# A threshold search by bits: where a finished pair's last steps stand among the counts of the other pairs

### Which function is being tuned?

```python
rel = jax.nn.relu(jnp.einsum('bqhd,bsd->bqhs', qib, kif))
iscore = jnp.einsum('bqhs,bqh->bqs', rel, wib * w_scale)
iscore = jnp.where(visible[None], iscore, -jnp.inf)
_, idx = lax.top_k(iscore, k_sel)           # k_sel = 256, L = 2048
...
logits = jnp.einsum('bqhd,bqkd->bhqk', qb, kg) * a_scale
p = jax.nn.softmax(jnp.where(valid[:, None], logits, -jnp.inf), axis=-1)
o = jnp.einsum('bhqk,bqkd->bqhd', p, vg)
```

### What was edited?

The slot in which a pair's last bit is counted used to be followed at once by both posts and both signs of that pair, with the picks two and three slots later. Now the posts are put two slots behind, the signs three, the picks four and five; so the count of the next pair stands ahead of the posts, and that of the pair after it ahead of the signs. The second edit keeps the rule that brings late steps forward when an attention tile ends to the two kinds `or` and `of` that it was for.

```diff
         def put_late(now, tiles=()):
             for item in sorted(late, key=lambda it: it[0]):
-                if item[0] <= now or item[1][1] in tiles and item[1][0] != "pick":
+                if item[0] <= now or item[1][0] in ("or", "of") and item[1][1] in tiles:
                     order.append(item[1])
                     late.remove(item)
...
                     order.append(("bit", k, 31 - i))
                     if i == 31:
-                        order += [("post", k, 0), ("post", k, 1), ("sg", k, 0), ("sg", k, 1)]
-                        late += [(slots + 2, ("pick", k, 0)), (slots + 3, ("pick", k, 1))]
+                        late += [(slots + d, (what, k, g)) for d, what, g in ((2, "post", 0), (2, "post", 1), (3, "sg", 0), (3, "sg", 1), (4, "pick", 0), (5, "pick", 1))]
                 slots += 1
                 put_late(slots)
```

### What does the profiler show before the change?

The page is one execution under the profiler, slowest core; times in us unless marked ns, Lnnn a source line. Parts: engine busy times, 40 slices in busy tenths (PEclk is TensorE's granted clock), DMA queues, the critical chain, the costliest instruction groups (busy, mean ns, idle before and its releaser), DMA issues. The chain is left out here.

```text
span 1797.5 us, 20327 instructions; the slowest of 8 cores (1788.8 to 1797.5 us)
## 1 busy us (share of the span) xinstructions
PE 1162.6 (65%) x5515; PEld 471.4 (26%) x5515; DVE 950.4 (53%) x1434; ACT 801.5 (45%) x1214; POOL 358.0 (20%) x1056
## 2 busy tenths in 40 slices
PE   2523558722100065465564549999879999999999
PEld 1212224300000011111110104444434444444444
DVE  2887827677998886868655533433531111111111
ACT  3632125557787597888785642221541110011100
POOL 0001020023454443535464300000001000000000
PEclk9766558855555587677776679999999999999999
DMA  7250430000000000000005308001995947334022
GB/s 162 70 94 14 75 78 1 1 0 7 6 1 0 1 1 7 7 7 7 7 13 84 53 25 118 1 1 40 260 235 81 134 74 150 105 47 71 1 71 94
DMA packets 90489, 98.97 MB, mean 55 GB/s; under 512 B 31796, under 2 KB 69720, under 8 KB 90360
## 3 DMA queue, kind: packets, MB, share of 16 engines
q0 software_dynamic: 42384, 41.69, 16.4%
q1 hardware_dynamic: 43680, 55.69, 10.8%
q10 hardware_dynamic: 4312, 0.28, 0.2%
HBM read 116.85 MB, written 21.10 MB: 77 GB/s over the span
## 5 line engine op out<-in xcount | busy, mean ns | idle before, releaser
L1241 DVE TENSOR_SCALAR_CACHE_REDUCE arena<-arena 128x1664 uint8<-128x1664 f32 (+6 forms) x224 | 316.0, 1411 | 109.5 <-POOL arena L1196 81.7
L1125 ACT ACTIVATE arena<-arena 128x1792 int8<-128x1792 f32 (+6 forms) x224 | 304.5, 1360 | 93.9 <-POOL arena L1196 86.7
L1193 POOL TENSOR_SCALAR arena<-arena 128x1 int32<-128x1 f32 x434 | 176.6, 413 | 262.0 <-DVE arena L1241 129.7
L1067 PE MATMUL psall<-arena 64*128 64x512 bf16 (+3 forms) x76 | 39.8, 524 | 268.6 <-ACT arena L1110 267.6
L1569 ACT ACTIVATE arena<-psall 128x512 f32<-128x512 f32 x88 | 52.6, 598 | 325.2 <-PE psall L1550 325.2
L1579 DVE TENSOR_TENSOR arena<-arena,psall 128x512 bf16<-128x512 f32 x88 | 60.5, 688 | 248.4 <-ACT arena L1569 248.4
L1548 PE MATMUL psall<-arena 128*128 128x512 bf16 x704 | 168.0, 382 | 0.0
L1550 PE MATMUL psall<-arena 128*128 128x512 bf16 x704 | 166.3, 379 | 0.0
L1097 PE MATMUL psall<-arena 128*128 128x512 bf16 x136 | 63.9, 470 | 150.6 <-ACT arena L1132 130.3
L1561 PE MATMUL psall<-arena 128*128 128x512 bf16 x704 | 152.3, 379 | 3.7 <-DVE arena L1579 3.7
L1132 ACT ACTIVATE arena<-psall 128x1024 bf16<-128x1024 f32 x136 | 138.4, 1023 | 14.6 <-PE psall L1089 14.2
(11 more groups left out here) (254 smaller groups left out, 1835.4 us busy)
## 6 DMA issues: line engine op xcount, KB each, us to landing
arena<-x SPq DMA_DIRECT2D x32, 512.0 KB, 11.2
arena<-w_ffn_gate POOLq DMA_DIRECT2D x10, 1024.0 KB, 10.9
arena<-w_ffn_up POOLq DMA_DIRECT2D x10, 1024.0 KB, 16.4
x_scratch<-arena SPq DMA_DIRECT2D x16, 512.0 KB, 15.4
arena<-x_scratch SPq DMA_DIRECT2D x32, 256.0 KB, 3.5
y<-arena SPq DMA_DIRECT2D x32, 256.0 KB, 2.4
arena<-w_ffn_down POOLq DMA_DIRECT2D x2, 2816.0 KB, 28.9
arena<-w_in POOLq DMA_DIRECT2D x4, 1024.0 KB, 16.5
```

Of the source, the lines that this page charges most:

```text
L1125: e.activation(out=junk_a[ca.n % 2][:, 0:width(qt)], in_=isc[qt], func=AF.Sign, bias=bias, accum_out=cnt[b][:, 1:2]).then_inc(ca.sem, ca.u ...
L1193: e.tensor_scalar(out=drop[b][:, g:g + 1], in0=cnt[b][:, g:g + 1], scalar1=off[g], scalar2=DNF[b][:, g, j:j + 1], op0=ALU.is_lt, op1=ALU.m ...
L1241: e.tensor_scalar(out=junk_d[:, 0:width(qt)], in0=isc[qt], scalar1=thr, scalar2=None, op0=ALU.is_ge, op1=ALU.add, accum_out=cnt[b][:, 0:1] ...
```

### How fast was the old version?

| what | value |
|---|---|
| time, median of 3 runs | 1800.42 us (1798.3 to 1800.59) |
| the profiled execution's own time | 1799.13 us |
| its span on the slowest core | 1797.5 us |
| TensorE busy | 1162.6 us, 65% |
| VectorE busy | 950.4 us, 53% |
| ScalarE busy | 801.5 us, 45% |
| GpSimd busy | 358.0 us, 20% |
| the counts on VectorE (L1241), 224 of them | 316.0 us, 1411 ns each |
| the counts on ScalarE (L1125), 224 of them | 304.5 us, 1360 ns each |

### What was expected?

The stretch from 575 to 1050 us was taken as bound by the round of counts and GpSimd steps plus stops forced by the fixed order; about 2.2 us for each of six pairs, some 13 us, gives 1787 us, range 1777 to 1798.

### Faster or slower?

Change in run time: -0.79%.

The changed kernel takes 1784.74 us (median; 1784.24 to 1787.10) where the kernel before, timed beside it, takes 1799.36 us: the ratio is 0.9921, with a 95% interval from 0.9904 to 0.9939, so about 14.2 us (0.0079 x 1800) are gained. The forecast was 1787 us. Ratios in this document leave out executions in which the cores of a die ran at a lower clock, so a plain median can stand apart from its ratio.

A forecast was written before the change was run, and what follows sets the result against it.

The forecast's parts named there:

- VectorE's stop as a price: At each pair's end VectorE waits at the post for the final threshold: 22.5 us over six pairs, at most 3.75 per pair.
- one count would cover most of VectorE's wait: At a pair's end, one other count ahead of the posts, 1.4 us on average, covers most of VectorE's wait.
- ScalarE's stop as a price: At each pair's end ScalarE waits at the signs for the posts: 30.9 us, at most 5.2 us per pair saved.
- The picks' cost taken as unchanged: During picks a pair of GpSimd steps takes 4.82 us and next candidates are late, before and after alike.
- The way to the other side: Later picks make TensorE and ScalarE wait for the following pair's mask; outweighing by 1 us per pair gives about 1807 us; slower 0.11.

### Why was the prediction right, and where it was not?

**The main cause is the place of the posts.** They used to follow a pair's last count at once, so VectorE stood until GpSimd had made the final threshold, with the next pair's count ready behind them in the fixed order. Behind that one count, VectorE's wait there fell from 23.9 to 14.3 us, and GpSimd serves the count's step during the post. With the posts alone put back, the changed kernel's ratio to the kernel before went from 0.9921 to 0.9972: 9.2 of the 14.2 us gained (0.0051 x 1800; the two intervals leave some 3.7 us either way).

**VectorE's stop as a price: right, its size in part by luck.** The forecast took at most 3.75 us per pair for VectorE and settled on 2.2 us for six pairs, 13 us in all. The intervals between the pairs' final thresholds shrank by 2.8, 1.9, 2.1, 1.8 and 2.2 us, then by 0.4; the last pair gave 1.5 us more behind its threshold. But the posts' share of that is 9.2 us, and the other 5.0 us are what moving signs and picks without the posts gained (ratio 0.9972). The forecast also held that one count would cover most of VectorE's wait. It took off 9.6 of 23.9 us, 1.4 us for each of seven pairs, which is one count's length (1.41 us on average), and 14.3 us stayed.

**ScalarE's stop as a price: wrong.** The forecast named ScalarE's 30.9 us ahead of the signs, 5.2 us per pair, as a second stop that the stretch pays for. With the picks moved and the posts in their old place, moving the signs as well took 21.2 us out of that wait (34.8 to 13.6), put 25.1 us into ScalarE's wait for candidates (58.6 to 83.7) and left the time as it was (1795.47 and 1796.23 us). ScalarE's counts end at a GpSimd step that also needs VectorE's count, so what ScalarE gained at the signs it lost at its next candidates.

**The picks' cost taken as unchanged: wrong.** The forecast held that the picks, beside which GpSimd's steps are slow, cost the same before and after, although the change moves them by two slots. Moving the picks alone by those two slots gave 4.7 us (ratio 0.9974, 0.9961 to 0.9988). Both engines then wait less for candidates (VectorE 77.0 to 74.3, ScalarE 63.9 to 58.6 us). GpSimd's slow steps beside the picks are not what is saved: all its steps of that kind together took 176.6 us before and 181.9 us with the picks moved. GpSimd's wait for VectorE's counts did fall (129.7 to 112.8 us over the whole execution); why the later slots do this was not taken apart and stays open. The forecast's 2.2 us per pair is not split by cause, so its total is met partly by a gain that it had put at nothing.

**The way to the other side: seen, and not paid.** The forecast feared that TensorE would wait for the mask at the next pair's attention. It does: 16.3 us in four waits, where it was 9.2 us in one. With signs and picks moved but the posts in place that wait was 20.3 us, and that kernel, too, was faster than the one before (ratio 0.9972, 0.9962 to 0.9982).

### What carries over to other kernels?

Where one fixed list orders the work of several engines, a step that waits for a result just asked for should stand behind work that is already ready. Here one such piece, a count of 1.4 us, gave most of the gain. Moving the posts behind a second count took 6.5 us more out of VectorE's wait there and gained nothing (ratio 0.9943, against 0.9921 with one count); that edit also left no count between the post and the pick behind it. So look at what becomes neighbours in the list: with two picks put directly behind each other, GpSimd waited up to 14.6 us for VectorE's next count, where it was 8.4 us, and half of the gain was lost (ratio 0.9961).

The length of a wait in the profile is not yet its price. On ScalarE 21 us of one were removed, and all came back at its next wait. So before such waits are summed, follow what each engine will wait for next.

### What did the runs show of the hardware?

A pair of GpSimd's small steps (L1192, x2, on 128x1 operands, in the changed kernel) took 0.70 us at 581.53 and 5.20 us at 588.12 us, when VectorE ran the start of a pick (L1266) and then its scan (L1267). VectorE's lines, and the view of the two GpSimd steps alone (shortest, median and longest in ns, then the two starts):

```profile
587.80 1.16 DVE L1266 TENSOR_SCALAR arena<-arena 128x1920 bf16<-128x1920 int8 x1
...
589.06 4.16 DVE L1267 TENSOR_TENSOR_SCAN arena<-arena 128x1920 f32<-128x1920 bf16 x1
```

```profile
L1192 POOL TENSOR_SCALAR arena<-arena x2: 1001/2554/4108, 588.1 to 589.2; 128x1 int32<-128x1 f32 x2
```

The first step took 1.00 us and ended at 589.12, 0.16 us behind the start of the pick (588.96). The second took 4.11 us and ended at 593.32, 0.10 us behind the scan (593.22). Beside a count two such steps took 0.30 us each (at 575.45 and 575.84 us). The scan reads two inputs, both from SBUF. The Trainium skill, page "SBUF — State Buffer", section "Who interferes with whom", states that a VectorE instruction with two SBUF inputs contends with a GpSimd instruction that reads SBUF, and that the loser blocks for the whole instruction; for the second step this trace agrees, with some 3.8 us lost. The start of the pick reads one SBUF input, so the rule as told here does not speak of the 0.7 us that the first step lost. No run here took the scan's second input away, so the cause itself was not tried.
